# Stick-breaking sums from a high and a low fp32r part, its scores and values moved beside the other mixers

### What is the reference?

```python
z = jnp.einsum('bhqd,bhkd->bhqk', qi, k) * SCALE
causal = kpos[None, :] < qpos[:, None]
log_1mb = jnp.where(causal, jax.nn.log_sigmoid(-z), 0.0)
after = lax.cumsum(log_1mb, axis=3, reverse=True) - log_1mb
log_a = jnp.where(causal, jax.nn.log_sigmoid(z) + after, NEG)
return jnp.einsum('bhqk,bhkd->bhqd', jnp.exp(log_a), v)
```

### What was edited?

The rounded part of softplus (stW_hi, a copy on ScalarE) and the remainder (stW_lo, a subtraction on VectorE) are new. The sums are then fp32r products of both parts with fp32r copies of the triangle and the ones. Scores and softplus of a piece are laid out so that both heads share one product: per part one matmul of 512 columns and two of 256. VectorE reads the scores in two pieces. The scores of pieces 0 and 1 move from position 45 to 42, where another mixer's values are, ahead of them; the values of pieces 0 and 1 and the scores of 2 and 3 stand together at 52; the values of 2 and 3 move from 67 to 72, ahead of another mixer's scores. The sums move from 50, 52, 62, 64 to 47, 49, 57, 59. The work on VectorE and ScalarE moves along, some of VectorE's to before the weight split of its position. Two small constants share memory with other data.

```diff
+        stW_lo = at("stW_lo", [4, 384], SCR + 6144, F32R)
+        stW_hi = [at("stW_hi0", [768], SCR + 12288, F32R), at("stW_hi1", [768], SG + 4096, F32R)]
-        low = new("low", [P])
+        low = at("low", [P], U + 57344)
+        low_r = new("low_r", [P], F32R)
+        ones_r = new("ones_r", [P], F32R)
-        inv = new("inv", [96])
+        inv = at("inv", [96], U + 26624)
+        st_hi = sem("st_hi")
+        st_lo = sem("st_lo")
+        sums_r = sem("sums_r")
...
         PIECES = range(4)
+        Z_BANK = (4, 2, 4, 6)
+        OUT_BANK = (2, 3, 6, 7)
 
         def piece(q):
             p = 2 * (q % 2)
-            return q // 2, p, stZ[:, p:p + 2], stW[:, p:p + 2], (q // 2) * 256 + p * 64
+            return q // 2, p, flat(stZ[:, p:p + 2]), flat(stW[:, p:p + 2]), (q // 2) * 256 + p * 64
+
+        def heads_of(t, lo, n):
+
+            return t[:, lo:lo + 2 * n].rearrange("p (h n) -> p h n", h=2)
 
         def pe_stick_z(pe, l, q):
             g, p, _, _, _ = piece(q)
             buf = stages[f"s{l}"][g]["buf"]
-            if q == 0:
-                pe.wait_ge(qt_copied, stages[f"s{l}"][1]["n"] + 1)
-            if q >= 2:
-                pe.wait_ge(y_st, 4 * l + q - 1)
+            pe.wait_ge(qt_copied, stages[f"s{l}"][g]["n"] + 1)
+            pe.wait_ge(pt_copied, stages[f"m{l}"][7]["n"] + 1)
+            if q == 3:
+                pe.wait_ge(o_done, stages[f"m{l}"][7]["group"] + 1)
+            b = Z_BANK[q]
             for hh in range(2):
                 h = p + hh
-                nc.tensor.matmul(ps[:, 4 + p + hh, 0:256], head_ops(buf, 1, h, 0, P), head_ops(buf, 0, h, 0, SEQ),
+                nc.tensor.matmul(ps[:, b + hh, 0:256], head_ops(buf, 1, h, 0, P), head_ops(buf, 0, h, 0, SEQ),
                                  start=True, stop=True)
-                mm = nc.tensor.matmul(ps[:, 4 + p + hh, 256:384], head_ops(buf, 1, h, P, SEQ),
+                mm = nc.tensor.matmul(ps[:, b + hh, 256:384], head_ops(buf, 1, h, P, SEQ),
                                       head_ops(buf, 0, h, P, SEQ), start=True, stop=True)
             mm.then_inc(st_z, 1)
 
         def pe_stick_r(pe, l, q):
             g, p, Z, W, _ = piece(q)
-            pe.wait_ge(st_sp, 4 * l + q + 1)
+            pe.wait_ge(st_lo, 4 * l + q + 1)
+            if q == 0:
+                pe.wait_ge(sums_r, 1)
+            if q == 0:
+                pe.wait_ge(st_neg, 4 * l + 2)
             if q >= 1:
                 pe.wait_ge(st_d, 4 * l + q)
-            for hh in range(2):
-
-                nc.tensor.matmul(ps[:, 2 + hh, 0:256], low[:], W[:, hh, 0:256], start=True, stop=False)
-                nc.tensor.matmul(ps[:, 2 + hh, 128:256], tri[:, P:2 * P], W[:, hh, 256:384], start=False, stop=True)
-                mm = nc.tensor.matmul(ps[:, 2 + hh, 256:384], low[:], W[:, hh, 256:384], start=True, stop=True)
+            if q == 2:
+                pe.wait_ge(y_st, 4 * l + 2)
+            for part, w in enumerate((stW_hi[q % 2], flat(stW_lo[:, p:p + 2]))):
+
+                nc.tensor.matmul(ps[:, 2], low_r[:], w[:, 0:512], start=(part == 0), stop=False)
+                nc.tensor.matmul(heads_of(ps[:, 2], 0, 256)[:, :, P:SEQ], ones_r[:], heads_of(w, 512, 128), start=False,
+                                 stop=(part == 1))
+                mm = nc.tensor.matmul(ps[:, 3, 0:256], low_r[:], w[:, 512:768], start=(part == 0), stop=(part == 1))
             mm.then_inc(st_r, 1)
 
         def pe_stick_v(pe, l, q):
             g, p, Z, W, c0 = piece(q)
-            pe.wait_ge(st_a, 4 * l + q + 1)
+            pe.wait_ge(st_a, 4 * l + q // 2 * 2 + 2)
             for hh in range(2):
                 v = [proj(2, 1)[:, kb, c0 + hh * 64:c0 + (hh + 1) * 64] for kb in range(2)]
-                o = ps[64 * hh:64 * hh + 64, 4 + p]
-                nc.tensor.matmul(o[:, 0:SEQ], v[0], Z[:, hh, 0:SEQ], start=True, stop=False)
-                mm = nc.tensor.matmul(o[:, P:SEQ], v[1], Z[:, hh, SEQ:384], start=False, stop=True)
+                o = ps[64 * hh:64 * hh + 64, OUT_BANK[q]]
+                nc.tensor.matmul(o[:, 0:SEQ], v[0], Z[:, hh * SEQ:(hh + 1) * SEQ], start=True, stop=False)
+                mm = nc.tensor.matmul(o[:, P:SEQ], v[1], Z[:, 512 + hh * P:512 + (hh + 1) * P], start=False, stop=True)
             mm.then_inc(st_o, 1)
 
 
         def pe_stick(pe, l, pos_):
-            steps = {45: [(pe_stick_z, 0), (pe_stick_z, 1)], 50: [(pe_stick_r, 0)], 52: [(pe_stick_r, 1)],
-                     55: [(pe_stick_v, 0), (pe_stick_v, 1)], 57: [(pe_stick_z, 2), (pe_stick_z, 3)],
-                     62: [(pe_stick_r, 2)], 64: [(pe_stick_r, 3)], 67: [(pe_stick_v, 2), (pe_stick_v, 3)]}
-            if pos_ == 45:
-                pe.wait_ge(o_done, stages[f"m{l}"][7]["group"] + 1)
-            if pos_ == 55:
+            steps = {42: [(pe_stick_z, 0), (pe_stick_z, 1)], 47: [(pe_stick_r, 0)], 49: [(pe_stick_r, 1)],
+                     52: [(pe_stick_v, 0), (pe_stick_v, 1), (pe_stick_z, 2), (pe_stick_z, 3)],
+                     57: [(pe_stick_r, 2)], 59: [(pe_stick_r, 3)], 72: [(pe_stick_v, 2), (pe_stick_v, 3)]}
+            if pos_ == 52:
                 pe.wait_ge(row_free[1], in_rest(l, 9))
             for step, q in steps.get(pos_, []):
                 step(pe, l, q)
 
-        def dve_stick(dve, l, pos_):
+        def dve_stick(dve, l, pos_, before=False):
             def scores(q):
                 g, p, Z, W, _ = piece(q)
                 dve.wait_ge(st_z, 4 * l + q + 1)
-                m = strictT[:].rearrange("p (o n) -> p o n", o=1).broadcast_to([P, 2, 384])
-                vlink(nc.vector.scalar_tensor_tensor(out=Z, in0=ps[:, 4 + p:6 + p, 0:384], scalar=0.125, in1=m,
-                                                     op0=ALU.mult, op1=ALU.add))
+                for lo, n, mark in ((0, SEQ, vmark), (SEQ, P, vlink)):
+                    m = strictT[:, lo:lo + n].rearrange("p (o n) -> p o n", o=1).broadcast_to([P, 2, n])
+                    mark(nc.vector.scalar_tensor_tensor(out=heads_of(Z, 2 * lo, n), in0=ps[:, Z_BANK[q]:Z_BANK[q] + 2, lo:lo + n],
+                                                        scalar=0.125, in1=m, op0=ALU.mult, op1=ALU.add))
                 nc.vector.scalar_tensor_tensor(out=W, in0=Z, scalar=-1.0, in1=Z, op0=ALU.mult,
                                                op1=ALU.min).then_inc(st_neg, 1)
 
...
                 nc.vector.scalar_tensor_tensor(out=W, in0=Z, scalar=0.0, in1=W, op0=ALU.max,
                                                op1=ALU.add).then_inc(st_sp, 1)
 
+            def low_part(q):
+                g, p, Z, W, _ = piece(q)
+                dve.wait_ge(st_hi, 4 * l + q + 1)
+                nc.vector.tensor_tensor(flat(stW_lo[:, p:p + 2]), W, stW_hi[q % 2][:].bitcast(F32),
+                                        ALU.subtract).then_inc(st_lo, 1)
+
             def weights(q):
                 g, p, Z, W, _ = piece(q)
                 dve.wait_ge(st_r, 4 * l + q + 1)
-                nc.vector.tensor_tensor(Z, Z, ps[:, 2:4, 0:384], ALU.subtract).then_inc(st_d, 1)
+                nc.vector.tensor_tensor(Z, Z, flat(ps[:, 2:4])[:, 0:768], ALU.subtract).then_inc(st_d, 1)
 
             def out(q):
                 g, p, Z, W, c0 = piece(q)
                 dve.wait_ge(st_o, 4 * l + q + 1)
-                nc.vector.tensor_copy(out_home(1)[:, q], ps[:, 4 + p, 0:SEQ]).then_inc(y_st, 1)
-
-            steps = {45: [(scores, 0)], 46: [(scores, 1)], 48: [(softplus, 0)], 49: [(softplus, 1)], 50: [(weights, 0)],
-                     52: [(weights, 1)], 55: [(out, 0), (out, 1)], 57: [(scores, 2)], 58: [(scores, 3)],
-                     60: [(softplus, 2)], 61: [(softplus, 3)], 62: [(weights, 2)], 64: [(weights, 3)],
-                     67: [(out, 2), (out, 3)]}
+                nc.vector.tensor_copy(out_home(1)[:, q], ps[:, OUT_BANK[q], 0:SEQ]).then_inc(y_st, 1)
+
+            if before:
+                steps = {45: [(softplus, 0)], 46: [(softplus, 1)], 55: [(softplus, 2)],
+                         56: [(softplus, 3), (low_part, 2)], 57: [(low_part, 3)]}
+            else:
+                steps = {42: [(scores, 0)], 43: [(scores, 1)], 46: [(low_part, 0)], 47: [(low_part, 1), (weights, 0)],
+                         49: [(weights, 1)], 52: [(scores, 2)], 53: [(scores, 3), (out, 0), (out, 1)],
+                         57: [(weights, 2)], 59: [(weights, 3)], 72: [(out, 2), (out, 3)]}
             for step, q in steps.get(pos_, []):
                 step(q)
 
...
                 act.wait_ge(st_exp, 4 * l + q + 1)
                 nc.scalar.activation(W, W, ACT.Ln, bias=1.0).then_inc(st_ln, 1)
 
+            def high_part(q):
+                g, p, Z, W, _ = piece(q)
+                act.wait_ge(st_sp, 4 * l + q + 1)
+                nc.scalar.activation(stW_hi[q % 2][:], W, ACT.Copy).then_inc(st_hi, 1)
+
             def weights(q):
                 g, p, Z, W, _ = piece(q)
                 act.wait_ge(st_d, 4 * l + q + 1)
```

(25 more changed lines are left out.)

### What did one profiled run look like?

One profiled execution on the slowest core, in us unless ns is written; L12 is line 12 of the kernel. 1 busy time (PEld: TensorE's weight loads), 2 busy tenths in 40 slices (PEclk: granted clock), 3 DMA queues, 4 the chain that ended last, 5 costly groups with the idle time before them and its releaser, 6 DMA issues.

```text
span 2950.2 us, 38101 instructions
## 1 busy us (share of the span) xinstructions
PE 2942.0 (100%) x13670; PEld 2420.9 (82%) x13670; DVE 2034.4 (69%) x2712; ACT 1458.6 (49%) x1822; POOL 289.0 (10%) x265
## 2 busy tenths in 40 slices
PE   9999999999999999999999999999999999999999
PEld 7888888888888778888888888888878888888887
DVE  6776766766557868667667665667787687777764
ACT  6554444444445554554444444455555545465553
POOL 0110000000005331100000000003400000420000
PEclk9999999999999999999999999999999999999999
DMA  7766666666666546666666666666555556655555
GB/s 267 233 185 193 190 195 193 192 192 196 193 195 188 158 137 194 197 200 192 192 193 192 191 196 194 187 195 200 160 168 158 164 180 188 190 155 167 157 164 171
DMA packets 281234, 549.44 MB, mean 186 GB/s; under 512 B 16928, under 2 KB 19760, under 8 KB 280720
## 3 DMA queue, kind: packets, MB, share of 16 engines
q1 hardware_dynamic: 276928, 531.45, 59.6%
q0 software_dynamic: 4176, 16.26, 1.6%
HBM read 540.82 MB, written 6.82 MB: 186 GB/s over the span
## 4 chain that ended last, share of the span: by engine, by line
PE 99%; DMA 0%; DVE 0%; ACT 0%; SPq 0%; issue 0%
PE ps L495 24%; PE ps L1019 22%; PE ps L551 16%; PE ps L503 12%; PE ps L1026 11%; PE ps L522 8%; PE ps L1172 1%; PE ps L1239 1%; PE ps L1272 1%; PE ps L1147 0%; PE ps L770 0%; PE ps L1300 0%; PE ps L829 0%; PE ps L1568 0%; PE ps L1927 0%; DMA mem_s<-mem 0%
## 5 line engine op out<-in xcount | busy, mean ns | idle before, releaser
L410 DVE TENSOR_TENSOR w_lo<-w_raw,w_hi 128x1024 fp32r<-128x1024 f32 x1008 | 1252.1, 1247 | 829.2 <-ACT w_hi L403 819.1
L403 ACT ACTIVATE w_hi<-w_raw 128x1024 fp32r<-128x1024 f32 x1008 | 1065.3, 1059 | 1346.4 <-PE ps L503 547.4
L1019 PE MATMUL ps<-w_hi,actT_hi 128*128 128x512 f32 x1408 | 548.0, 389 | 0.0
L1019 PE MATMUL ps<-w_hi,actT_lo 128*128 128x512 f32 x1408 | 547.7, 389 | 0.0
L551 PE MATMUL ps<-w_hi,actT_hi 128*128 128x512 f32 x960 | 387.1, 403 | 0.0
L1026 PE MATMUL ps<-w_lo,actT_hi 128*128 128x512 f32 x1408 | 376.3, 389 | 0.0
L551 PE MATMUL ps<-w_hi,actT_lo 128*128 128x512 f32 x960 | 374.8, 390 | 0.0
L495 PE MATMUL ps<-w_hi,hidT_hi 128*128 128x512 f32 x864 | 318.9, 390 | 0.3 <-DVE hidT_hi L1329 0.3
L1019 PEld LDWEIGHTS ps<-w_hi,actT_lo 128*128 128x128 f32 x1408 | 264.4, 188 | 54.9
L1026 PEld LDWEIGHTS ps<-w_lo,actT_hi 128*128 128x128 f32 x1408 | 264.3, 188 | 54.9
L1019 PEld LDWEIGHTS ps<-w_hi,actT_hi 128*128 128x128 f32 x1408 | 264.2, 188 | 54.8
(11 more groups left out here) (311 smaller groups left out, 3176.8 us busy)
## 6 DMA issues: line engine op xcount, KB each, us to landing
w_raw<-ffn_w_in SPq DMA_DIRECT2D x352, 512.0 KB, 4.4
w_raw<-w_in SPq DMA_DIRECT2D x256, 512.0 KB, 3.7
w_raw<-ffn_w_out SPq DMA_DIRECT2D x176, 512.0 KB, 4.5
w_raw<-w_out SPq DMA_DIRECT2D x64, 512.0 KB, 3.8
w_raw<-attn_w_in SPq DMA_DIRECT2D x48, 512.0 KB, 3.7
w_raw<-xattn_w_kv SPq DMA_DIRECT2D x32, 512.0 KB, 6.4
w_raw<-attn_w_out SPq DMA_DIRECT2D x32, 512.0 KB, 3.8
w_raw<-xattn_w_q SPq DMA_DIRECT2D x16, 512.0 KB, 3.8
```

The lines of the kernel that those rows point to most:

```text
L403: nc.scalar.activation(w_hi[:, v % NS], w_raw[:, v % NS], ACT.Copy).then_inc(w_hi_done, 1)
L410: nc.vector.tensor_tensor(w_lo[:, v % NS], w_raw[:, v % NS], w_hi[:, v % NS].bitcast(F32), ALU.subtract).then_inc(w_lo_done, 1)
L1019: nc.tensor.matmul(ps[:, 2 * b + tb], lhs[:, k, tb * P:(tb + 1) * P], w_hi[:, s, kk * CB:(kk + 1) * CB], start=(k == 0 and part == 0), sto ...
```

### How long did it take before?

| | before |
|---|---|
| time, median of 3 | 2952.33 us |
| profiled execution, own time | 2952.0 us |
| its span | 2950.2 us |
| TensorE busy | 2942.0 us (100%) |
| VectorE busy | 2034.4 us (69%) |
| ScalarE busy | 1458.6 us (49%) |
| granted TensorE clock | 0.999 |

### What happened to the run time?

The edit cost 0.52% of the run time.

The changed kernel takes 2966.91 us, the median of 5 runs (2965.33 to 2968.95), against 2952.33 us before: 14.6 us more, a ratio of 1.0052 (95% interval 1.0041 to 1.0063). It is slower, by half a per cent.

What follows compares the result with a forecast made beforehand. TensorE, busy over the whole span, was taken as the bound. Gain -8.5, first-sums waits +10 and row copies +3 summed to about +4.5 us: 2957 us, range 2944 to 2966; faster 0.30, within 0.2% 0.32, slower 0.38.

Steps and rivals of the forecast that it cites:

- Cheaper matmuls, and scores and values beside other mixers: On TensorE, eight pieces' sums save 6.6 us and fewer changes of operand shape 1 to 3; gross gain about 8.5 us.
- VectorE is behind at position 42: Its copy there ends only at 2200.3 us, the chain at about 2214; TensorE waits about 5 us per layer, 10 in all.
- ScalarE may still be in Exp and Ln: At position 55, the second Exp and Ln may delay the row's copy-out: 0 to 2.5 us per layer, 3 in the sum.
- A wait costs its own length: Unstated: the sum counts TensorE's waits as 10 and 3 us, with no term for slower matmuls behind them.
- the case in which VectorE and ScalarE reach the first sums in time: Strongest way to the other side: the wait at the first sums vanishes and the kernel takes about 2944 us.

### Why the prediction missed the size, though not the sign

The change was slower by 14.6 us (2952.33 to 2966.91 us) because the sums were moved to places that the steps of VectorE and ScalarE feeding them could not reach in time: TensorE, busy throughout before, now stands idle twice in each of the two layers, 5.0 and 2.8 us, and runs at half clock for some microseconds behind each wait. The prediction had the first wait right. It had the second too small, and it put the half clock at nothing.

- *Cheaper matmuls, and scores and values beside other mixers, gain about 8.5 us.* Nearly right: about 8.0. A piece's sums fell from 1.74 to 0.93 us, which is 3.2 us per layer. A stretch around the mixer that took 226.05 us per layer before took 229.87 with both waits filled by unused matmuls, which kept the clock up: 3.8 us more with 7.8 us of filled waits in it, so the gain is 4.0 us per layer. What it holds beyond the sums, about 1.5 us in all, is the shared places, forecast by an estimate of 1 to 3. With the same arithmetic but the steps four to five positions later, without one of the shared places, the kernel took 2944.45 us against 2951.04 before, a gain of 6.6 us.
- *VectorE is behind at position 42, so the low part of softplus can't be ready before about 2214 us, and TensorE waits 5 us per layer.* Right: 2214.4 us and 5.0. It was forecast by adding up program order: the copy, two score passes, Exp, the table load, Ln, softplus, and then the two new steps with weight splits between them. The earlier places alone do not make this wait: with fp32 sums at the same places, without the two new steps, it was about 0.5 us. The new steps are 0.8 and 0.95 us of work. So 1.8 us of work delays the sums by 4.5 us, through the splits and the other piece's steps that stand among them in the queues.
- *ScalarE may still be in Exp and Ln when the row after position 55 must be copied out, 0 to 2.5 us per layer; 3 us went into the sum for both.* Mis-sized: 2.8 us in each layer, 5.6 in all. An Exp, a table load of 1.28 us and a Ln stood in front of the copy in ScalarE's order. The wait does not come from the rounding and the subtraction: without them, with fp32 sums at the same places, it had the same 2.65 us of idle time. With all steps at later places it was gone; no run moved ScalarE's steps alone.
- *A wait costs its own length.* This was not said, but the sum has no term beyond it, and here it failed. Behind each wait matmuls of 512 columns took 0.43 instead of 0.23 us: in the first layer 0.94 us more for the sums, 1.13 for the seven matmuls behind them, and 1.52 behind the second wait, 3.6 us per layer, 7.2 in all. With unused matmuls through both waits the pace stayed at 0.23 us and the kernel took 7.8 us more than before instead of 14.6, which puts the clock at about 7 us as well.

With the measured terms the sum is -8.0 + 10.0 + 5.6 + 7.2 = 14.8 us, against 14.6 measured. TensorE's busy time, 2942.0 us both before and after, fits it: what the cheaper matmuls save and what the slow clock adds nearly cancel. The forecast had the first two terms nearly right and lacked some 10 us: 2.6 of the row's copy and 7.2 of the clock, and so the time came out just over the upper end of its range.

The prediction also priced the case in which VectorE and ScalarE reach the first sums in time, at about 2944 us. In the change they do not; with all steps at later places they do, and the kernel took 2944.45 us. That the two agree so closely is in part luck: the gain there was 6.6 us and not 8.5, from a kernel before that took 1.3 us less in that set of runs.

The clock is what rows show: granted 1.00 of 2.4 GHz up to 2209 us, with TensorE busy throughout; a mean of 0.54 from 2214.5 to 2219, so mostly the lower level of 1.2 GHz, after 5 us of idling; and 1.00 again from 2219, with TensorE busy since the end of the wait. The Trainium skill, page "TensorE: Matmul & The Clock Gate", section "Part 1: The HAM clock gate", says that the slow level is the default and that activity of the engine releases it. The trace agrees: the share fell from 1.00 to 0.54 across the idle 5 us and came back to 1.00 with the matmuls behind it.

### What carries over to other kernels?

When TensorE is the bound and other engines feed it in program order, price a moved step by the whole queue in front of it: take the last time at which the feeding engine is known to be behind, add every instruction in its order, and compare with the time at which the consumer now stands. Two steps of 1.8 us of work made TensorE wait 4.5 us longer here because they stood among weight splits and another piece's steps, and the same arithmetic four to five positions later gained 6.6 us. Look also at what else waits in the queues that the chain fills, such as the copy that frees an accumulator, and add to a wait of several microseconds the slow matmuls that follow it, here 3.6 us for 7.8 us of waits.

### What did the runs show of the hardware?

- A wait of TensorE with 2.65 to 2.66 us of idle time was followed by 3.0 to 6.1 us of matmuls at half pace (0.43 us for 512 columns instead of 0.23), one with 4.84 us by about 4.3 us. The 6.1 us stand in the second layer of the kernel with fp32 sums, so the time lost behind a wait does not follow from its length alone. Behind two waits of about 0.5 us between starts, in the same kernel, the pace stayed at 0.23 to 0.24 us. In the change the first matmuls after both waits were already slow; in the first layer with fp32 sums the first after the long wait was not, and the next ones were.
- An Exp followed by a Ln cost a table load of 1.28 us each time, and it lies both in the chain to the first sums and in front of the row's copy. The Trainium skill, page "ScalarE: Activation LUTs", section "Table sets: the hidden batching unit", lists a set that holds both functions, with which one load would do for the pair. The trace shows a load at each of the mixer's four changes from Exp to Ln; no run tried the set.
